# Six RMS norms: VectorE adds six of the eight blocks of squares, TensorE sums four blocks over the partitions

### What is the reference?

```python
def rmsnorm(x, g):
    ms = jnp.mean(xf * xf, axis=-1, keepdims=True)
    return (xf * lax.rsqrt(ms + EPS) * g)

# first block, after the mixer
h = h + rmsnorm(mixed @ w_out, g_mix_post)                       # norm 2
hn = rmsnorm(h, g_ffn_pre)                                       # norm 3
f = jnp.square(jax.nn.relu(hn @ w_ff1)) @ w_ff2
h = h + rmsnorm(f, g_ffn_post)                                   # norm 4
# second block
xn = rmsnorm_2(h, g_mix)                                         # norm 5
h = h + mixer(xn @ w_in) @ w_out_2
h = h + memory_cross_attention(rmsnorm_2(h, g_cross), rmsnorm_2(mem, g_mem), ...)  # norm 6; mem: norm 1
h = h + peer_ffn(rmsnorm_2(h, g_ffn), ...)                       # norm 7: 128 experts gathered per token
return rmsnorm_2(h, g_final)
```

### What was edited?

For each of norms 2 to 7 VectorE adds blocks 2 and 3, then 4 and 5, to blocks 0 and 1 of SQ; TensorE then sums blocks 0, 1, 6 and 7 in one call, and waits inside it for the last squares. The calls between chunks go.

```diff
-    def sums_pe(i, j):
-        nc.tensor.wait_ge(s_sqp, 4 * (i - 2) + j + 1)
-        if j == 0:
-            nc.tensor.wait_ge(s_rt, i)
-        for k in (2 * j, 2 * j + 1):
-            mm = nc.tensor.matmul(psN[:, 0:T2], ones[:, :], SQ[:, k, 0:T2], start=(k == 0), stop=(k == KT - 1))
-        if j == 3:
-            mm.then_inc(s_ms, 1)
+    def squares_dve(i, link):
+        for j in (1, 2):
+            nc.vector.wait_ge(s_sqp, 4 * (i - 2) + j + 1)
+            ins = nc.vector.tensor_tensor(SQ[:, 0:2, 0:T2], SQ[:, 0:2, 0:T2], SQ[:, 2 * j:2 * j + 2, 0:T2], ALU.add)
+            if j == 1:
+                link(ins)
+        ins.then_inc(s_sqa, 1)
+
+    def sums_pe(i):
+        nc.tensor.wait_ge(s_rt, i)
+        nc.tensor.wait_ge(s_sqa, i - 1)
+        for k in (0, 1, 6, 7):
+            if k == 6:
+                nc.tensor.wait_ge(s_sqp, 4 * (i - 2) + 4)
+            mm = nc.tensor.matmul(psN[:, 0:T2], ones[:, :], SQ[:, k, 0:T2], start=(k == 0), stop=(k == 7))
+        mm.then_inc(s_ms, 1)
...
# in ff2_pe
-                if kg == 2 and mg:
-                    sums_pe(4, mg - 1)
...
# VectorE's program
         prenorm_dve(1, MEM, "g_mem_2", MEM, link)
+        squares_dve(2, link)
         postnorm_dve(2, YSF, FIRST["w_out"], 1, "g_mix_post", link, mark)
+        squares_dve(3, link)
         prenorm_dve(3, H2, "g_ffn_pre", XN2, link)
...
         repeat(dve, 4, square)
+        squares_dve(4, link)
         postnorm_dve(4, ZSF, FIRST["w_ff2"], 4, "g_ffn_post", link, mark)
+        squares_dve(5, link)
         prenorm_dve(5, H2, "g_mix_2", XN2, link)
...
         add_dve("w_out_2")
+        squares_dve(6, link)
         prenorm_dve(6, H2, "g_cross_2", XN2, link)
         cross_dve(link)
         add_dve("xo")
+        squares_dve(7, link)
         prenorm_dve(7, H2, "g_ffn_2", XN2, link)
...
# TensorE's program
             chunk_pe(FIRST["w_out"], j, RRB, T2)
-            sums_pe(2, j - 1)
-        sums_pe(2, 3)
+        sums_pe(2)
         chunk_pe(FIRST["xk0"], 0, MEM, T2, fresh=2)
-        sums_pe(3, 0)
-        sums_pe(3, 1)
...
-        chunk_pe(FIRST["xk0"], 1, MEM, T2, mid=lambda: rest(3))
+        chunk_pe(FIRST["xk0"], 1, MEM, T2, mid=lambda: sums_pe(3))
...
         ff2_pe(FFH, T2)
-        sums_pe(4, 3)
+        sums_pe(4)
         chunk_pe(FIRST["xk1"], 0, MEM, T2, clear=FIRST["w_ff2"] + 12)
-        sums_pe(5, 0)
-        sums_pe(5, 1)
-        chunk_pe(FIRST["xk1"], 1, MEM, T2, mid=lambda: rest(5))
+        chunk_pe(FIRST["xk1"], 1, MEM, T2, mid=lambda: sums_pe(5))
...
             chunk_pe(FIRST["w_out_2"], j, CAT, T2)
-            if j:
-                sums_pe(6, j - 1)
-        tok_pe(FIRST["xvb"], 0, MEM, mid=lambda: sums_pe(6, 3))
+        tok_pe(FIRST["xvb"], 0, MEM, mid=lambda: sums_pe(6))
...
             chunk_pe(FIRST["xo"], j, OX, T2)
-            if j:
-                sums_pe(7, j - 1)
-        sums_pe(7, 3)
+        sums_pe(7)
```

More of the change, by code:

```diff
@@ L246, in build @@
     s_a = sem("s_a")
+    s_sqa = sem("s_sqa")
     s_ms, s_rt, s_xn, s_sqm, s_sqp, s_hp = (sem(n) for n in ("s_ms", "s_rt", "s_xn", "s_sqm", "s_sqp", "s_hp"))
@@ L2100, in _ @@
             chunk_pe(FIRST["w_out"], j, RRB, T2)
-            sums_pe(2, j - 1)
-        sums_pe(2, 3)
+        sums_pe(2)
         chunk_pe(FIRST["xk0"], 0, MEM, T2, fresh=2)
-        sums_pe(3, 0)
-        sums_pe(3, 1)
-        def rest(i):
-            sums_pe(i, 2)
-            sums_pe(i, 3)
-        chunk_pe(FIRST["xk0"], 1, MEM, T2, mid=lambda: rest(3))
+        chunk_pe(FIRST["xk0"], 1, MEM, T2, mid=lambda: sums_pe(3))
         for j in range(4):
```

### Where does the old version spend its time?

One profiled execution on the slowest core, in us unless ns is written; L12 is line 12 of the kernel. 1 busy time (PEld: TensorE's weight loads), 2 busy tenths in 40 slices (PEclk: granted clock), 3 DMA queues, 4 the chain that ended last, 5 costly groups with the idle time before them and its releaser, 6 DMA issues.

```text
span 1654.1 us, 14539 instructions
## 1 busy us (share of the span) xinstructions
PE 1326.1 (80%) x5214; PEld 939.6 (57%) x5214; DVE 962.5 (58%) x1843; ACT 337.8 (20%) x669; POOL 490.0 (30%) x390
## 2 busy tenths in 40 slices
PE   7999999999999999999599988555655556666554
PEld 5665678888888888878488876222222222222221
DVE  7799974132311000311712168898989899889877
ACT  2444332411100000113312112111112121111111
POOL 2376670000000000000000023755555555455550
PEclk9899999999999999999799999877778777777787
DMA  6222223244344444342023259999999999999995
GB/s 236 77 77 76 77 102 108 104 172 157 126 153 152 152 150 153 128 153 102 0 102 127 95 205 367 382 421 422 422 421 422 422 422 421 422 422 422 421 422 210
DMA packets 55150, 389.75 MB, mean 236 GB/s; under 512 B 6336, under 2 KB 6656, under 8 KB 8368
## 3 DMA queue, kind: packets, MB, share of 16 engines
q0 software_dynamic: 37488, 271.20, 39.7%
q1 hardware_dynamic: 16560, 115.48, 19.4%
q10 hardware_dynamic: 1040, 2.26, 0.4%
HBM read 387.88 MB, written 1.05 MB: 235 GB/s over the span
## 4 chain that ended last, share of the span: by engine, by line
PE 54%; DMA 25%; DVE 14%; POOL 2%; ACT 2%; issue 2%; ACTq 0%; DVEq 0%
PE psD L930 15%; DMA feat<-in_expert,arena 13%; DMA ring<-in_expert,arena 12%; PE psD L978 7%; PE psD L384 7%; PE psD L881 6%; PE psD L949 3%; PE psD L1078 3%; PE psB L1506 2%; PE psD L874 1%; POOL feat L1669 1%; PE psN L313 1%; PE psY L1506 1%; DVE feat L537 1%; PE psD L575 1%
## 5 line engine op out<-in xcount | busy, mean ns | idle before, releaser
L930 PE MATMUL psD<-feat,ring 128*128 128x256 f32 (+1 forms) x1248 | 278.0, 383 | 6.8 <-DVE feat L338 3.2
L930 PEld LDWEIGHTS psD<-feat,ring 128*128 128x128 f32 x1248 | 238.4, 192 | 41.3 <-issue 3.6
L1669 POOL DMA_INDIRECT arena<-in_expert,arena x102 | 137.1, 1344 | 208.8 <-DVE arena L1649 52.8
L1857 POOL DMA_DIRECT2D arena<-in_sub x1 | 0.6, 577 | 546.8 <-ACT feat L1391 546.8
L881 PE MATMUL psD<-feat,ring 128*128 128x256 f32 (+1 forms) x576 | 139.2, 398 | 3.2 <-ACT feat L916 3.2
L1682 DVE CUSTOM_DVE_ANT_0 arena<-arena,feat 128x1024 f32<-128x1024 f32 x102 | 120.8, 1220 | 14.0 <-DMA arena<-in_expert,arena 14.0
L881 PEld LDWEIGHTS psD<-feat,ring 128*128 128x128 f32 x576 | 110.0, 195 | 31.4 <-issue 10.7
L1669 POOL DMA_INDIRECT feat<-in_expert,arena x77 | 108.8, 1413 | 56.8 <-DVE feat L1716 16.1
L1506 PE MATMUL psB<-arena 128*128 128x512 f32 x96 | 67.5, 860 | 67.5 <-ACT arena L1581 67.5
L978 PE MATMUL psD<-feat,ring 128*128 128x256 f32 x512 | 111.2, 379 | 0.0
L1682 DVE CUSTOM_DVE_ANT_0 feat<-feat 128x1024 f32<-128x1024 f32 x77 | 93.0, 1222 | 31.2 <-DMA feat<-in_expert,arena 31.2
(11 more groups left out here) (494 smaller groups left out, 2195.5 us busy)
## 6 DMA issues: line engine op xcount, KB each, us to landing
ring<-in_w SPq DMA_DIRECT2D x108, 1024.0 KB, 4.8
arena<-in_expert,arena POOLq DMA_INDIRECT x102, 26.9
feat<-in_expert,arena POOLq DMA_INDIRECT x77, 28.7
feat<-in_xT SPq DMA_DIRECT2D x2, 544.0 KB, 4.7
arena<-in_w_akv POOLq DMA_DIRECT2D x1, 1024.0 KB, 5.3
feat<-in_memT POOLq DMA_DIRECT2D x1, 1024.0 KB, 5.9
out<-feat SPq DMA_DIRECT2D x4, 256.0 KB, 4.8
ring<-in_expert,arena POOLq DMA_INDIRECT x60, 28.0
```

The source lines that it names most:

```text
L930: mm = nc.tensor.matmul(psD[:, 2 * (c % 2) + m, 0:T], ring[:, c % RING, k, m * P:(m + 1) * P], x[:, k], start=(k == 0), stop=(k == KT - 1))
L1669: (nc.gpsimd.indirect_dma_start(GPAIR[b], None, a["expert"], bass.IndirectOffsetOnAxis(ap=EID[:, t, c:c + 1], axis=0)) .then_inc(s_gb[b], 16))
```

### How long did it take before?

| | before |
|---|---|
| median of 3 runs | 1659.71 us |
| the profiled execution | 1655.81 us |
| its span | 1654.1 us |
| PE busy | 1326.1 us (80%) |
| DVE busy | 962.5 us (58%) |
| ACT busy | 337.8 us (20%) |
| sums of norms 2 to 7 (L313) | 96 records, from 410.9 to 952.0 us |
| chain that ended last | PE 54%, DMA 25%, DVE 14% |

### What was expected?

The prediction took TensorE to bound the kernel from the mixer's output to the last norm. Its terms, 6.9 + 2.6 + 1.3 = 10.8 us, were taken as 10.5 for small stalls: 1649 us, range 1645 to 1653.

### Faster or slower?

Change in run time: -0.42%.

The changed kernel took 1653.18 us (median of 7 runs, 1649.46 to 1655.16) against 1660.25 us of the kernel before on the same chip (7 runs, 1657.05 to 1661.82): a ratio of 0.9958, 95% interval 0.9947 to 0.9970, so 7.0 us faster. A second set on another chip gave 1652.78 against 1661.74 us, ratio 0.9953 (0.9939 to 0.9967), by the ratio 7.8 us. The forecast was 1649 us, 10.5 us faster, in a range of 1645 to 1653; the measured 1653.18 us lie just above it. The traced execution after took 1654.03 us, with a span of 1652.3 us.

What follows compares the result with a forecast made beforehand.

Steps and rivals of the forecast that it cites:

- The main cause of the gain: From the mixer's output to the last norm: TensorE bounds, and each of six norms loses four matmuls, 1.73 us each.
- norms 2, 3, 5 and 6: After the mixer, the second projection and ahead of both feed-forwards: additions end in time, 1.73 us kept each, 6.9 in all.
- the norm of the feed-forward's output: Three inline pairs of sums go; the first two matmuls fill the wait for the square, so 2.6 us are kept.
- The last norm: 2.6 us of sums go, but additions queue behind the residual's last: 1.3 us given back, 1.3 kept.
- The later gathers begin earlier by as much: Behind the last norm: the gathers start earlier by the sum of the norms' gains, 10.8 us.

### Why the prediction missed

**The main cause of the gain was seen rightly.** TensorE bounds the stretch from the mixer's output to the last norm, and the matmuls of sums that are gone from its line between the weight chunks are what made the kernel 7.0 us faster (1653.18 against 1660.25 us). Each norm lost four matmuls, 1.73 us; the forecast was that norms 2, 3, 5 and 6 keep that, and the norm of the feed-forward's output 2.6 us, 9.5 us in all. From the memory norm's sums to the first product behind norm 5, TensorE took 336.1 us in all four traces with these norms unchanged and 328.3 us in all six with them changed: 7.8 us, the 3 x 1.73 + 2.6 us foreseen for norms 2 to 5. On to the chunks ahead of the last norm, the kernel before took 519.4 and 518.9 us in its two traces, the changed one 509.0 and 510.2: 9.5 us by the means. That the sum is met so exactly there is in part luck, since over all ten traces it is 10.3 us (519.5 against 509.2) and traces of like kernels lie up to 1.4 us apart. VectorE's additions took the 0.69 us foreseen and made nobody wait there.

**The last norm was the first step that failed.** The forecast counted three pairs of sums between its chunks as gone (2.6 us) and 1.3 us lost in waiting, so 1.3 us kept. Only two pairs stood in line. In the kernel before the third pair ran after the last chunk, while TensorE would have waited for the last square anyway, as its timeline shows:

```profile
949.60 1.03 PE L313 MATMUL psN<-feat,ones 128*128 128x256 f32 x4
```

The fourth pair started at 951.20 us, behind a wait of 0.58 us for that square. So 1.73 us were to be had, and the additions queued behind the residual's last one cost 1.5 us of them: from the last chunk's end to the root 4.2 us in place of 2.7. That leaves 0.2 us, in the second trace of the changed kernel (32.1 against 32.3 us from the chunks to the root). In the first trace the sums behind the 2.20 us of idling ran at a granted clock of 0.54 and took 3.64 us in place of 1.97, and the stretch was 33.8 us: 1.5 us lost. A trace of the changed kernel with only its first gather, which comes later, held back shows the slow sums too: 0.56, 3.38 us, and a stretch of 33.5 us. So the term forecast at 1.3 us kept came out between 0.2 us kept and 1.5 us lost. With both additions put ahead of the residual's last addition the same stretch took 30.6 us, and the kernel 1649.30 us against 1662.05 of before: 10.8 us faster by the ratio. That this is the sum which the forecast had for the change is chance, as the terms are others. With the last norm put back to eight blocks summed on TensorE the kernel took 1651.01 us, 9.5 us faster by the ratio, so beside the other five norms the last one's part of the change brings nothing that these runs show. Changed alone in the kernel before, it did bring something: 1657.35 against 1662.05 us, 4.7 us by the ratio. The one trace of that kernel has 0.2 us of this at the norm itself and 2.3 us in the faster query product behind it; where the rest comes from stays open.

**TensorE's clock was left out.** Beside the sums, the first query product behind the norm took 8.1 us in the kernel before, at a granted clock of 0.66, 7.1 in both traces of the changed one, at 0.76, and 5.42 at full clock where the wait in the last norm was filled with products without use (that kernel: 1650.56 us, 10.3 us faster than before by the ratio). It took 5.42 us as well with the last norm changed alone, where nothing filled the wait, so the filling is not shown to be the cause. The forecast took every duration at full clock. The Trainium skill, "TensorE: Matmul & The Clock Gate", in the section "What's actually happening", puts the clock down to how busy TensorE has lately been. The runs agree in part: the same wait of 2.20 us was followed by sums of 3.64 us in one trace of the changed kernel and of 1.97 in the other, so the length of one idle stretch does not tell the clock behind it.

**"The later gathers begin earlier by as much" held for the gathers and not for the end.** From the memory norm's sums to the first gather the kernel before took 574.5 and 573.9 us, the changed one 564.5 and 564.1: 9.9 us less by the means, against 10.8 foreseen. But the end does not follow the first gather. Behind the last norm TensorE makes the queries that choose the experts, from eight chunks of weights, and scores them chunk by chunk. The end follows the last of these scores by 625.0 to 626.2 us in all ten traces of this study, and the chain that ended last runs through these query chunks, not through the first gathers, in all eight with the gathers free. Between the first gather and the last score lies a stretch of 53.1 us in one trace of the kernel before and 60.7 in the other, 60.2 and 59.1 in the changed one. It holds a stall of up to 4.9 us at the third query chunk, right after the gathers' start, where ScalarE copies the chunk's result out of PSUM late, and a chunk at a lower clock behind it. The first trace of the kernel before has neither. The stall is not of the change's making, as the second trace of the kernel before shows it too. With the first gather held back until that copy it vanished from both kernels, and these two stood at 1659.73 and 1649.69 us: 10.0 us apart in the medians, 8.1 by their ratios to the kernel before. But the chain then ran through the gathered rows, so the hold put another limit in the stall's place. The forecast missed this stretch, having taken the gathers' start for what sets the end.

Added up from the memory norm's sums to the end, by the means of two traces each, the changed kernel gained 9.5 us up to the chunks ahead of the last norm, lost 0.6 from there to the norm's root, gained 1.0 to the first gather, lost 2.8 from there to the last query score and 0.1 to the end: 7.0 us, where the forecast had 9.5 + 1.3 = 10.8. The 2.8 us are the least certain, as the two traces of the kernel before lie 7.6 us apart in that stage.

What stays open: how much of the 2 to 3 us between the 9.9 us at the first gather and the 7.0 to 7.8 us at the end (7.1 and 9.0 by the medians) is this stretch's spread, since the intervals of the runs are as wide as that; and what TensorE or the signal of its chunk waits for in the stall. The profile names no releaser, and TensorE's ends are modelled: the Trainium skill, "Perfetto Trace Analysis", in the section "Summary: the profiler window per engine type", calls TensorE's reported end an estimate, so the late signal may as well be a late last matmul. No run here shows which.

### What carries over to other kernels?

Moving sums from TensorE to VectorE pays by the matmuls that stand in line between chunks; those that run while TensorE waits for something else anyway bring nothing when they go. Where VectorE feeds the sums, put its additions ahead of the operation that everything waits for, not behind it: the same additions, one step earlier, made the last norm 1.5 to 3.2 us shorter. And find the event that the end follows at a constant distance in several traces before carrying a gain through to the end.

### What did the runs show of the hardware?

Two traces of one and the same kernel, 1655.81 and 1664.43 us, differed by 7.6 us in the 50 to 60 us after the gathers' start: a trace is one execution, and a gain of 7 us has to be read from the stages as well as from the times. The start of the gathers went with a stall of TensorE's chain of 3 to 5 us in all six traces of changed kernels in which they were free to start, and in one of two of before; with the gathers held for a chunk it was in neither of two, and TensorE waited 2.57 and 3.70 us for ScalarE at a later chunk instead. And one and the same wait of 2.20 us ahead of the same eight records of sums was followed by a granted clock of 0.54 and 0.56 in two traces (3.64 and 3.38 us) and of 1.00 in two others (1.97 us each); with 2.3 us of work without use in the wait it was 1.00 in the one trace taken.
